# Differential attention in a three-branch layer: head-width score tiles on 64 rows, wider query blocks and interleaved projections

**Profile.** One profiled execution on the slowest core, in us unless ns is written; L12 is line 12 of the kernel. 1 busy time (PEld: TensorE's weight loads), 2 busy tenths in 40 slices (PEclk: granted clock), 3 DMA queues, 4 the chain that ended last, 5 costly groups with the idle time before them and its releaser, 6 DMA issues.

```text
span 1705.3 us, 27926 instructions; the slowest of 8 cores (1675.1 to 1705.3 us)
## 1 busy us (share of the span) xinstructions
PE 1511.2 (89%) x9120; PEld 778.5 (46%) x9120; DVE 760.0 (45%) x1490; ACT 756.4 (44%) x1350; POOL 338.6 (20%) x297
## 2 busy tenths in 40 slices
PE   2899998879987999999917998998799979999997
PEld 1345665554433444444414455666444434444443
DVE  4403455448446223522554145454663652244225
ACT  6224666755443222322354256767454432233223
POOL 1000000003214333333310000000040333333333
PEclk9788899989998999999958999999899989999999
DMA  8312102200431355444340111101004114445442
GB/s 240 56 15 23 26 2 27 26 2 1 75 50 28 56 84 67 71 80 81 50 59 13 26 14 26 27 2 27 1 12 85 29 28 84 80 103 133 84 75 102
DMA packets 43354, 88.14 MB, mean 52 GB/s; under 512 B 2256, under 2 KB 33744, under 8 KB 39120
## 3 DMA queue, kind: packets, MB, share of 16 engines
q0 software_dynamic: 36592, 65.57, 24.7%
q1 hardware_dynamic: 6336, 20.12, 3.4%
q10 hardware_dynamic: 288, 0.66, 0.2%
HBM read 143.53 MB, written 8.39 MB: 89 GB/s over the span
## 4 chain that ended last, share of the span: by engine, by line
PE 75%; DVE 9%; issue 9%; DMA 3%; ACT 3%; SPq 1%; DVEq 1%; POOL 0%; ACTq 0%; POOLq 0%
PE PS L203 21%; PE PS L409 19%; PE PS L419 9%; PE PS L310 9%; PE PS L210 7%; PE PS L282 6%; DVE OT L863 2%; DMA RING<-w_c 1%; DMA X<-x 1%; PE PS L286 1%; DVE XS L661 1%; PE PS L233 1%; PE PS L433 1%; DVE VN L808 1%; DVE OUN L724 1%
## 5 line engine op out<-in xcount | busy, mean ns | idle before, releaser
L203 PE MATMUL PS<-HT,RING 128*128 128x512 bf16 x1792 | 420.3, 392 | 21.3 <-DVE YA L692 11.4
L409 PE MATMUL PS<-HT,RING 128*128 128x512 bf16 x1536 | 348.4, 384 | 8.9 <-DMA RING<-w_c 4.5
L494 ACT ACTIVATE PTB<-PS 128x512 bf16<-128x512 f32 x576 | 293.0, 580 | 130.1 <-PE PS L282 110.3
L845 DVE TENSOR_TENSOR M<-PS,GT 128x512 f32<-128x512 f32 x192 | 132.5, 691 | 372.7 <-PE PS L419 275.6
L583 ACT ACTIVATE GT<-PS,VPP 128x512 bf16<-128x512 f32 x192 | 131.5, 687 | 351.0 <-PE PS L409 350.9
L203 PEld LDWEIGHTS PS<-HT,RING 128*128 128x128 bf16 x1792 | 176.4, 100 | 233.2 <-issue 71.8
L310 PE MATMUL PS<-VA,PTB 128*128 128x130 bf16 x2176 | 222.8, 224 | 20.6 <-ACT PTB L494 11.5
L409 PEld LDWEIGHTS PS<-HT,RING 128*128 128x128 bf16 x1536 | 151.5, 99 | 195.5 <-issue 19.0
L282 PE MATMUL PS<-QK 128*128 128x256 bf16 (+1 forms) x1152 | 214.2, 273 | 0.0
L310 PEld LDWEIGHTS PS<-VA,PTB 128*128 128x128 bf16 x2176 | 145.5, 99 | 78.5 <-issue 37.6
L900 POOL DMA_DIRECT2D RING<-w_in_p x22 | 19.5, 889 | 592.8 <-PE PS L203 428.1
(11 more groups left out here) (107 smaller groups left out, 1423.3 us busy)
## 6 DMA issues: line engine op xcount, KB each, us to landing
RING<-w_c POOLq DMA_DIRECT2D x32, 1152.0 KB, 9.8
RING<-w_in_p POOLq DMA_DIRECT2D x14, 1024.0 KB, 11.5
X<-x SPq DMA_DIRECT2D x16, 512.0 KB, 14.4
RING<-w_out_p POOLq DMA_DIRECT2D x8, 1024.0 KB, 10.0
y<-X SPq DMA_DIRECT2D x16, 512.0 KB, 2.8
RING<-w_in_p POOLq DMA_DIRECT2D x8, 512.0 KB, 7.4
GREP<-post_g_rep SPq DMA_DIRECT2D x2, 512.0 KB, 3.8
GREP<-pre_g_rep ACTq DMA_DIRECT2D x1, 512.0 KB, 5.7
```

The lines of the kernel that those rows point to most:

```text
L203: ins = pe.matmul(out=PS[:, b, :], lhsT=W[:, k, col0:col0 + 128], rhs=HT[:, k, tb * 512:(tb + 1) * 512], start=(k == 0), stop=(k == 7))
L409: ins = pe.matmul(out=PS[:, b, :], lhsT=W[:, (n * 8 + k) * 128:(n * 8 + k + 1) * 128], rhs=HT[:, k, tb * 512:(tb + 1) * 512], start=(k == ...
L494: drain(act.activation(out=M.PTB[:, i % 4, :, c0:256], in_=Sb[:, :, c0:256], func=AF.Exp, scale=0.125), b)
L845: drain(dve.tensor_tensor(out=(M.M0, M.M1, M.M1)[n][:], in0=PS[:, b, :], in1=M.GT[:, n, :], op=ALU.mult), b)
```

**Timings so far.**

- median time, 2 runs: 1708.59 us (1706.2 to 1710.98)
- profiled execution: 1706.37 us, span of its slowest core 1705.3 us
- TensorE busy: 1511.2 us (89%)
- VectorE busy: 760.0 us (45%)
- ScalarE busy: 756.4 us (44%)
- chain that ended last: TensorE 75%, VectorE 9%, issue 9%
- first to last score matmul, layer 0: 139.9 to 364.0 us
- first to last score matmul, layer 1: 985.5 to 1203.7 us

**Computes.**

```python
def diff_attention(q, k, v, lam):        # 4 heads, 2 maps, Dk = 64, Dv = 128
    s = jnp.einsum('bhmqd,bhmkd->bhmqk', qb, k).astype(jnp.float32) * scale
    s = jnp.where(mask, s, -jnp.inf)     # mask: key chunk of 64 <= query chunk of 64
    p = jax.nn.softmax(s, axis=-1)
    a = p[:, :, 0] - lam * p[:, :, 1]
    return jnp.einsum('bhqk,bhkd->bhqd', a.astype(v.dtype), v)
...
o = diff_attention(q, k, v, lam)
o = rms_norm(o, subln_g) * (1.0 - lam_init)
```

**Patch.** Query blocks are 512 wide and run in ascending order. Each map's scores are a matmul on 64 rows (rows 0 to 63 for map 0, 64 to 127 for map 1) with 512 columns, each into its own bank; the zero-padded second copy of the queries and its memsets are gone. One exponential serves both maps (1024 elements; 768, 512 and 256 on the diagonal), so a head has 40 blocks and two pairs of score banks. The outputs of a query block (four tiles, two maps) lie in the three banks 4, 5 and 6, which are not doubled. The causal mask is added by two matmuls on 64 rows instead of one on a single row. The background work is dealt out evenly, a few single matmuls after each block. The inverse root of the output normalisation moves from ScalarE and VectorE to GpSimd (a power), and the last head's transposes come behind the first unit of the pooling stage.

```diff
-ITEMS = [(pos, qb, kt) for pos, qb in enumerate(QORDER) for kt in range(2 * qb + 2)]
+ITEMS = [(h, qb, kt, kt - 4 * qb) for h in range(4) for qb in range(4) for kt in range(4 * qb + 4)]
+NI = len(ITEMS) // 4
+def background(h):
+    te = [("TE", h - 1, 0), ("TE", h - 1, 1)] if h > 0 else []
+    qk = [("QK", h + 1, u) for u in range(8)] if h < 3 else []
+    return qk[:3] + te[:1] + qk[3:5] + te[1:] + qk[5:]
+def background_due(h, i):
+    n = 8 * len(background(h))
+    return min(n, n * (i + 1) // (NI - 3))
+def o_place(j, m):
+    a = 2 * j + m
+    return 4 + a // 3, (a % 3) * 130
...
-            for m in range(2):
-                ins = pe.matmul(out=Sb[:, m, c0:256], lhsT=M.QK[:, h % 2, 2, kt * 128:(kt + 1) * 128],
-                                rhs=M.QK[:, h % 2, m, qb * 256 + c0:(qb + 1) * 256],
-                                start=(m == 0), stop=(r < 0 and m == 1), skip_group_check=True)
-            if r >= 0:
-                ins = pe.matmul(out=Sb[:, :, r * 128:r * 128 + 64], lhsT=M.MA[0:1, :],
-                                rhs=M.MB[0:1, :].rearrange("p (m n) -> p m n", m=2),
-                                start=False, stop=True, skip_group_check=True)
+            for m in range(2):
+                rows = slice(64 * m, 64 * m + 64)
+                ins = pe.matmul(out=PS[:, b0 + m, c0:512], lhsT=M.QK[rows, h % 2, 1, kt * 128:(kt + 1) * 128],
+                                rhs=M.QK[rows, h % 2, 0, qb * 512 + c0:(qb + 1) * 512],
+                                start=True, stop=(r < 0), skip_group_check=True)
+            if r >= 0:
+                for m in range(2):
+                    rows = slice(64 * m, 64 * m + 64)
+                    ins = pe.matmul(out=PS[:, b0 + m, c0:c0 + 64], lhsT=M.MA[rows, :], rhs=M.MB[rows, :],
+                                    start=False, stop=True, skip_group_check=True)
...
+        def weighted(g):
+            h, qb, kt, r = ITEMS[g]
+            wait_drained(("S", l, g))
+            for j in range(max(r, 0), 4):
+                for m in range(2):
+                    b, c = o_place(j, m)
+                    first = kt == 0 and c == 0
+                    if first:
+                        open_bank(("O", l, h, qb, b), b)
+                    ins = pe.matmul(out=PS[:, b, c:c + 130], lhsT=M.PTB[:, g % 3, m, j * 128:(j + 1) * 128],
+                                    rhs=M.VA[:, kt, h, 0:130], start=first, stop=(r == j), skip_group_check=True)
+                    if (r, j, m) in ((1, 1, 0), (2, 2, 1), (3, 3, 1)):
+                        filled(ins, ("O", l, h, qb, b))
...
+        for g in range(4 * NI):
+            h = g // NI
+            if g + 2 < 4 * NI:
+                scores(g + 2)
+            weighted(g)
+            for n in range(background_due(h, g % NI - 1) if g % NI else 0, background_due(h, g % NI)):
+                background_matmul(h, n)
...
+            if ui == 0:
+                for half in range(2):
+                    for u in range(8):
+                        te_matmul(3, half, u)
...
-                drain(act.activation(out=M.PTB[:, i % 4, :, c0:256], in_=Sb[:, :, c0:256], func=AF.Exp, scale=0.125), b)
+            drain(act.activation(out=M.PTB[:, g % 3, :, c0:512], in_=PS[:, b - 1:b + 1, c0:512], func=AF.Exp,
+                                 scale=0.125), b)
...
-        dve.memset(M.QK[64:128, :, 0, :], 0.0).then_inc(S.zero, 1)
-        dve.memset(M.QK[0:64, :, 1, :], 0.0).then_inc(S.zero, 1)
...
+        def o_out(h, qb, j, free):
+            tt = 4 * qb + j
+            (b0, c0), (b1, c1) = o_place(j, 0), o_place(j, 1)
+            stepped()
+            step(dve.tensor_scalar(out=M.T1[:], in0=PS[:, b1, c1:c1 + 128], scalar1=M.RS[:, 2 * j + 1:2 * j + 2],
+                                   scalar2=ST[:, 8:9], op0=ALU.mult, op1=ALU.mult))
+            stepped()
+            ins = dve.scalar_tensor_tensor(out=M.OUN[:, tt, :], in0=PS[:, b0, c0:c0 + 128], scalar=M.RS[:, 2 * j:2 * j + 1],
+                                           in1=M.T1[:], op0=ALU.mult, op1=ALU.add)
...
+                if r == 1:
+                    weights_recip(h, qb, 4, 3)
+                    o_out(h, qb, 0, None)
+                elif r == 2:
+                    weights_recip(h, qb, 5, 3)
+                    o_out(h, qb, 1, 4)
+                    o_out(h, qb, 2, 5)
+                elif r == 3:
+                    weights_recip(h, qb, 6, 2)
+                    o_out(h, qb, 3, 6)
...
+            pool.tensor_scalar(out=M.OR[:, 0, :], in0=M.ST2[:, 0:16], scalar1=1.0 / 128, scalar2=EPS, op0=ALU.mult,
+                               op1=ALU.add).then_inc(S.oms, 1)
+            pool.tensor_tensor(out=M.OR[:, 1, :], in0=M.OR[:, 0, :], in1=M.NHALF[:], op=ALU.pow).then_inc(S.orstd, 1)
```

More of the change, by code:

```diff
@@ L19 @@
 NPP = 33
-QORDER = (7, 0, 6, 1, 5, 2, 4, 3)
 NP = 16 + 1040
@@ L90, in build @@
     M.rcnt_d = din("rcnt", [128, 4, 16])
-    M.mask_a_d = din("mask_a", [1, 128])
-    M.mask_b_d = din("mask_b", [1, 128])
+    M.mask_a_d = din("mask_a", [128, 128])
+    M.mask_b_d = din("mask_b", [128, 64])
     M.y_d = nc.dram_tensor("y", [T, D], F32, kind="ExternalOutput").ap()
@@ L108, in build @@
     M.JL = sb("JL", [128, 2, 64], F32)
-    M.MA = sb("MA", [1, 128], BF16)
-    M.MB = sb("MB", [1, 128], BF16)
+    M.MA = sb("MA", [128, 128], BF16)
+    M.MB = sb("MB", [128, 64], BF16)
+    M.NHALF = sb("NHALF", [128, 16], F32)
+    M.OR = sb("OR", [128, 2, 16], F32)
     M.PS = nc.alloc_psum_tensor("PS", [128, 8, 512], F32)
@@ L114, in build @@
     with tmp("LAMV", [128, 4, 64], F32) as M.LAMV, tmp("VA", [128, NT, 4, 130], BF16) as M.VA, \
-            tmp("QK", [128, 2, 3, T], BF16) as M.QK:
+            tmp("OUN", [128, NT, 128], F32) as M.OUN, tmp("PTB", [128, 3, 2, 512], BF16) as M.PTB, \
+            tmp("QK", [128, 2, 2, T], BF16) as M.QK:
+        with tmp("RS", [128, 8], F32) as M.RS, tmp("T1", [128, 128], F32) as M.T1, tmp("JO", [128, 128], F32) as M.JO:
+            pass
         with tmp("XS", [128, 2, D], BF16) as M.XS, tmp("JA", [128, D], BF16) as M.JA:
[L117 to L120, removed]
             pass
@@ L124, in build @@
                 tmp("WB", [128, NP], F32) as M.WB, tmp("PL", [128, 2, 1024], BF16) as M.PL, \
-                tmp("T16", [128, 16], F32) as M.T16, tmp("TMPB", [128, 2, 512], BF16) as M.TMPB:
+                tmp("T16", [128, 16], F32) as M.T16, tmp("TMPB", [128, 2, 512], BF16) as M.TMPB, \
+                tmp("ONB", [128, NT, 128], BF16) as M.ONB:
             pass
@@ L148, in build @@
     S.drained = [sem(f"bank_drained{b}") for b in range(8)]
-    S.lam_exp, S.ss, S.sq, S.osq = sem("lam_exp"), sem("x_squares"), sem("x_roots"), sem("o_roots")
+    S.lam_exp, S.ss, S.sq = sem("lam_exp"), sem("x_squares"), sem("x_roots")
     S.ssq, S.vn, S.pss, S.psq = sem("sgu_roots"), sem("sgu_scaled"), sem("out_squares"), sem("out_roots")
@@ L156, in build @@
     S.pssum, S.xd, S.swz = sem("out_sums"), sem("x_upper_done"), sem("sw_masked")
+    S.nhalf, S.oms, S.orstd = sem("minus_half_set"), sem("o_mean_squares"), sem("o_rstd")
     S.yb, S.ycp, S.m0, S.mg, S.xp = sem("yb_done"), sem("yc_gated"), sem("m0_done"), sem("mg_done"), sem("x_lower_done")
@@ L250, in pe_program, with qk_matmul @@
         holder = {}
-        def qk_unit(h, u, b):
+        def qk_matmul(h, u, k, b):
+            if u == 0 and k == 0:
+                holder["W"] = k8(weights(l, f"QK{h}"), 256)
+            key = ("QK", l, h, u)
+            if k == 0:
+                open_bank(key, b)
+            col0, tb = (u // 4) * 128, u % 4
+            ins = pe.matmul(out=PS[:, b, :], lhsT=holder["W"][:, k, col0:col0 + 128],
+                            rhs=HT[:, k, tb * 512:(tb + 1) * 512], start=(k == 0), stop=(k == 7))
+            if k == 7:
+                filled(ins, key)
+            if u == 7 and k == 7:
+                last_use[(l, f"QK{h}")] = key
@@ L253, in qk_unit, with te_matmul @@
+        def te_matmul(h, half, u):
+            key = ("TE", l, h, half)
             if u == 0:
-                holder["W"] = k8(weights(l, f"QK{h}"), 256)
-            proj_fm(holder["W"], (u // 4) * 128, u % 4, ("QK", l, h, u), b)
+                pe.wait_ge(S.onb, 4 * l + h + 1)
+                open_bank(key, 7)
+            ins = pe.transpose(out=PS[:, 7, :].bitcast(BF16)[:, u * 128:(u + 1) * 128], in_=M.ONB[:, half * 8 + u, :],
+                               identity=M.IDENT[:])
             if u == 7:
-                last_use[(l, f"QK{h}")] = ("QK", l, h, 7)
+                filled(ins, key)
@@ new lines, in background_matmul, with scores @@
+        def background_matmul(h, n):
+            kind, hh, u = background(h)[n // 8]
+            if kind == "QK":
+                qk_matmul(hh, u, n % 8, 7)
+            else:
+                te_matmul(hh, u, n % 8)
+        def scores(g):
+            h, qb, kt, r = ITEMS[g]
+            c0 = 128 * max(r, 0)
+            b0 = 2 * (g % 2)
+            wait_drained(("QK", l, h, 4 + kt // 4))
```

(133 more changed lines are left out.)

**Effect.** New time over old: 1.076, so slower.

The changed kernel takes 1839.3 us (median of 11 runs; 1710.0 for the kernel before, 10 runs): a ratio of 1.076, 95% interval 1.069 to 1.083. It is 7.6% slower, where 1.3% faster was forecast. The spans of the profiled executions are 1820.0 us after and 1705.3 before.

What follows compares the result with a forecast made beforehand. TensorE was taken to bound the two attention stages. From 1708 us, 18 for the stage ends and 3 for the memsets were subtracted, with a little from scores and exponentials: 1686 us, range 1640 to 1728.

Steps and rivals of the forecast that it cites:

- What bounds the stage: Both attention stages (about 225 and 220 us): TensorE bounds them, busy over 90% of the first three heads; the fourth follows ScalarE.
- Score matmuls side by side, price of changing the row mode: Attention heads: score time falls from 14.5 to 7.3 us, row switching costs about 4.5 us more; net gain about 3 us.
- Two microseconds of stall a block end: TensorE stalls an estimated 2 us at each of 32 block ends, since the three output banks are not doubled.
- Waits that replace earlier ones: Block-end stalls come partly in place of waits TensorE had, so the stages stay near equal: 0 to 5 us a layer.
- No price for the clock: The sum to 1686 us has no term for a lower TensorE clock in the attention stages.
- Eighteen microseconds won at the end of the stages: Stage end: pooling projections fill TensorE's idle 8.18 and 1.5 us around the last head's normalisation; 9 us a layer, 18 in all.
- Three microseconds for the missing memsets: Layer 1's start: the missing memsets give about 3 us.
- The slower side: Block ends hold TensorE 4 us, single matmuls wait on bank 7: over 60 us more, 1750 us; slower by over 2%: 0.10.

**Why the prediction was wrong.**

**Main cause.** The kernel went from 1710 to 1839 us because TensorE stands still for VectorE in the attention stages and then runs at a lower clock. The outputs of a 512-query block lie in three PSUM banks without a second set, and VectorE empties them in one serial chain, four tiles of 1.3 to 1.6 us each. TensorE meets the full banks at the 32 block ends and waits 59.7 us in all. The background (the next head's projection and the transposes of the head before) goes through a single bank, bank 7. The cast that frees it can stand in VectorE's order behind that chain, and the next unit of eight matmuls follows the last one without a pause: TensorE waits 61.9 us more for casts. Copying the three output banks to SBUF as soon as they are full, with the steps of the tiles spread over later blocks, took the changed kernel from a ratio of 1.076 to the kernel before to one of 1.017 (1717 us); the waits for output banks fell to 12.3 us and those for casts to 44.8. Running the background in whole units on top took it to 0.986, 1666.6 us. The converse holds too: the old kernel with one pair of output banks instead of two went from 1687 to 1885 us.

**What bounds the stage: right.** TensorE was said to set the pace of the attention stages, and it did: its idle time there rose by 102 us, and the stages grew by 120.

**Score matmuls side by side, price of changing the row mode: right in kind.** The prediction took the two 64-row matmuls to run side by side and to pay some 0.2 us a block for the changes of mode. A full block at full clock takes 0.32 us from scores to weighted sums and 0.56 from there to the next scores, 0.88 in all. Two old blocks took 0.98 in the last head, where ScalarE set the pace. The Trainium skill, TensorEngine Tiling (Array Packing), section Tiling Modes, says that different tiles can execute matmuls in parallel and that changing the mode drains the engine. The trace agrees: two 512-column matmuls with the change behind them took 0.32 us instead of the 0.43 on 128 rows, and the eight weighted sums with the change behind them 0.56 instead of the 0.46 that they take when a 128-row matmul follows. With scores on 128 rows again the changed kernel took 1834 us, a ratio of 1.086, so the 64 rows were no cause of the loss.

**Two microseconds of stall a block end: the size fits one of two waits.** The forecast was 2 us at each of 32 ends, and the waits for output banks measured 59.7 us, 1.9 each. VectorE's chain, put at about 1.6 us a tile, took 5.97 us for four tiles. The missing term was the second wait, 61.9 us for the casts that free bank 7. The prediction held it only in its sentence on the slower side. TensorE's idle time in the two stages rose by 102 us (from 42 to 144).

**Waits that replace earlier ones: wrong.** The stages were taken to stay within 5 us a layer because the stalls would partly stand in place of old waits. They grew by 57 and 63 us. Little could be replaced: the kernel before idled 21 us a layer there, and in layer 0 the new waits for output banks and casts alone came to 60 us. It was also overlooked that with the background dealt out evenly the next unit's first matmul follows the last one of the unit before, and both need the same bank. With the output banks copied out, 44.8 us of such waits were left; a pause of about one block between units cut them to 13.9 and the time from 1717 to about 1684 us. Whole units took 1666.6; what makes the other 18 us stays open.

**No price for the clock: wrong.** The sum took every block at full clock. After a block end with three waits of 0.68, 0.93 and 1.12 us, in 5 us of which TensorE was busy for 1.93, it was granted 1.2 GHz for the next 5 us, in which it worked without a pause. The stages' mean granted clock fell from 0.94 and 0.98 to 0.82 and 0.83 (the 0.94 holds 40 us at 0.81 with which this core began the stage). Its price can be read from the kernel with copies and whole units, which issues the same matmuls in the stage: 181.2 us busy at 0.95, against 210.6 at 0.82, so 29 us a layer. The idle time differs by 50 us a layer (71.0 against 20.6). Together these are the 80 us by which its first stage is shorter (201.8 against 281.6). The Trainium skill, TensorE: Matmul & The Clock Gate, section A second HAM failure mode: psum-queue depth-cycling, tells of short idles between groups of matmuls that make the clock change between its two levels. By that rule, the trace agrees: layer 0's stage shows 0.82 on average, and single windows at 1.00 and at 0.50.

**Eighteen microseconds won at the end of the stages: wrong.** The first pooling projections, put behind the last head to fill TensorE's wait for its normalisation, fill only 7.07 us. VectorE's last chain, 2.90 us for the power on GpSimd and 2.29 us for the normalisation end 12 us after the last weighted sum (8 us before the change), and the second half of the transposes waits 7.21 us more, since VectorE drains the first half only behind the pooling steps. TensorE idles 12.2 us there, against 9.7 before.

**Three microseconds for the missing memsets: about right.** TensorE's wait for the first normalised input of layer 1 was 27.2 to 30.4 us on the eight cores before and 24.3 to 27.4 after.

**The slower side: right in kind, too small.** The prediction named this outcome, TensorE held for VectorE's whole chain and the single matmuls waiting on bank 7, with 1750 us and little weight. What it lacked were the size of the second wait and the clock.

**What to carry to other kernels.**

When a tile grows so that its output banks can't be doubled, price the whole serial chain that empties them at every block end, and copy the banks out first if that chain is longer than TensorE's other work. List everything that stands behind this chain in the same engine's order: a short cast there can hold a bank that has nothing to do with the block. Evenly dealt background work needs a pause at each change of its bank, and here whole units did better still (1667 us, against 1684 with the pause). The stops of TensorE cost twice in this kernel, once as idle time and once as slow matmuls (50 and 29 us a layer).

**What was not expected of the hardware.**

- The slower clock also followed waits that were each short: none of the three at the block end shown was over 1.12 us, and the next 5 us ran at 0.50. The old kernel with a single pair of output banks waited 2.6 us on average, 62 times, and its first stage ran at 0.88 on average.
- GpSimd took 2.90 us to raise 128x16 elements to a power; ScalarE's square root of the same elements took 0.21 us, and 1.28 us for loading its table.
- VectorE copied 390 fp32 elements per partition from PSUM in 0.56 us, while its steps for one tile straight from the banks took 1.3 to 1.6 us; the copies of a whole block, 0.56 + 0.56 + 0.42 us, free what a chain of nearly 6 us held.
